# The last half's down-projection with one token range five groups ahead of the other

## The diff under test

It acts in the feed-forward block of layer 1, second half, alone (`apart`, hf 1). The order of the 16 groups becomes: pieces 0, 1 and 2 for both ranges, then pieces 3 to 7 for range 2, then pieces 3 to 7 for range 3. As pieces 3 to 7 are used twice, five groups apart, each gets a buffer of its own, in room that the up-projection has freed (`xnh` for two, the buffers of its weights for three, the last of which reaches into `sgf`). Piece 3 is asked for ahead of piece 2, then pieces 4 to 7; only piece 2 waits for a group of the down-projection. ScalarE makes the factor of range 2 after evicting group 11, that of range 3 after group 15.

```diff
+            self.apart = not norm_ahead
+            if self.apart:
+                self.groups[1] = [(dc, rr) for dc in range(3) for rr in range(2)] + [(dc, 0) for dc in range(3, 8)] + [(dc, 1) for dc in range(3, 8)]
...
+        def wd_tile(self, hf, dc):
+            return self.wd_late[dc - 3] if self.apart and hf == 1 and dc >= 3 else self.wd[dc % 2]
+
+        def wd_event(self, hf, dc):
+            return (self.wu_in[dc - 4], ("d", dc)) if self.apart and hf == 1 and dc >= 4 else (self.wd_in[dc % 2], (hf, dc))
+
         def load_wd(self, pool, hf, dc):
-            if dc >= 2:
+            e, k = self.wd_event(hf, dc)
+            if self.apart and hf == 1 and dc >= 3:
+                pool.wait_ge(self.up.sem, self.up[1, 21, 1])
+                if dc == 3:
+                    pool.wait_ge(self.wd_in[1].sem, self.wd_in[1][1, 1])
+                if dc == 7:
+                    pool.wait_ge(self.m.sem, self.m[1, 21])
+            elif dc >= 2:
                 pool.wait_ge(self.dn.sem, self.dn[hf, dc - 2, hf])
...
-                for dc in range(2, 8):
+                for dc in (3, 2, 4, 5, 6, 7) if self.apart and hf == 1 else range(2, 8):
                     self.load_wd(pool, hf, dc)
...
-                        m = pe.matmul(PS(self.dbank(i)), lhsT=self.wd[dc % 2][:, k, :], rhs=self.mT[:, k, rr * 512:(rr + 1) * 512], start=(k == 0), stop=(k == 21))
+                        m = pe.matmul(PS(self.dbank(i)), lhsT=self.wd_tile(hf, dc)[:, k, :], rhs=self.mT[:, k, rr * 512:(rr + 1) * 512], start=(k == 0), stop=(k == 21))
...
-                    if i % 2 == 0:
-                        pe.wait_ge(self.wd_in[dc % 2].sem, self.wd_in[dc % 2][hf, dc])
+                    if (dc, 1 - rr) not in self.groups[hf][:i]:
+                        e, k = self.wd_event(hf, dc)
+                        pe.wait_ge(e.sem, e[k])
...
-                    if i >= 14:
+                    if self.apart and hf == 1:
+
+                        if i in (11, 15):
+                            self.act_post_rstd(act, hf, 0 if i == 11 else 1)
+                    elif i >= 14:
                         self.act_post_rstd(act, hf, rr)
...
+        wd_late=[buf(f"wdl{i}", O + off, [22, 128], BF16) for i, off in enumerate(
+            (16 * KB, 16 * KB + 5632, 91 * KB, 91 * KB + 5632, 91 * KB + 2 * 5632))],
```

More of the change, by code:

```diff
@@ L870, in __init__ @@
             self.groups = [[(dc, rr) for dc in range(8) for rr in ((1, 0) if hf == 0 else (0, 1))] for hf in range(2)]
+            self.apart = not norm_ahead
+            if self.apart:
+                self.groups[1] = [(dc, rr) for dc in range(3) for rr in range(2)] + [(dc, 0) for dc in range(3, 8)] + [(dc, 1) for dc in range(3, 8)]
             self.wu_in = [dma_ev(n + f"wu{i}_in", [(hf, fc) for hf, fc in hfc if fc % 4 == i]) for i in range(4)]
-            self.wd_in = [dma_ev(n + f"wd{i}_in", [(hf, dc) for hf in range(2) for dc in range(8) if dc % 2 == i]) for i in range(2)]
+            self.wd_in = [dma_ev(n + f"wd{i}_in", [(hf, dc) for hf in range(2) for dc in range(8) if dc % 2 == i and not (self.apart and hf == 1 and dc > 3)]) for i in range(2)]
+            if self.apart:
+                for i in range(4):
+                    self.wu_in[i].plan([("d", 4 + i)])
             self.sqk = [(r, c) for r in (0, 1) for c in range(8)]
@@ L948, in load_wd @@
                 pool.wait_ge(self.dn.sem, self.dn[0, 6 + dc, 0])
-            pool.dma_start(out=self.wd[dc % 2].rearrange("p a b -> p (a b)"), in_=w_down_r[self.l][dc]).then_inc(*self.wd_in[dc % 2].inc((hf, dc)))
+            pool.dma_start(out=self.wd_tile(hf, dc).rearrange("p a b -> p (a b)"), in_=w_down_r[self.l][dc]).then_inc(*e.inc(k))
         def pool_add(self, pool, r, c):
```

## The computation

```
def rms_norm(x, g): return x * rsqrt(mean(x * x, axis=-1) + 1e-6) * g
def conv_ffn(xn, w_up, conv_w, conv_b, w_down):      # D_MODEL 1024, D_FF 2816
    h  = xn @ w_up                                   # (S, 2 * 2816)
    hc = conv_b + sum(pad(h)[:, j:j + S] * conv_w[j] for j in range(3))
    g, u = split(hc, 2)
    return (silu(g) * u) @ w_down
...
h = conv_ffn(rms_norm(x, ffn_norm_pre[l]), ffn_w_up[l], ffn_conv_w[l], ffn_conv_b[l], ffn_w_down[l])
x = x + rms_norm(h, ffn_norm_post[l])
```

## Where the time went without the edit

| what | before |
|---|---|
| time, median of 3 runs | 2256.53 us |
| lowest run | 2251.81 us |
| profiled execution: time of the run | 2263.88 us |
| profiled execution: span of the slowest core | 2261.7 us |
| spans of the eight cores | 2230.7 to 2261.7 us |
| TensorE matmuls, share of the span | 93% |
| VectorE / ScalarE / GpSimd | 55% / 50% / 26% |
| chain that ended last: down-projection matmuls (L1045) | 13% |

### Its profile

One profiled execution on the slowest core, in us unless ns is written; L12 is line 12 of the kernel. 1 busy time (PEld: TensorE's weight loads), 2 busy tenths in 40 slices (PEclk: granted clock), 3 DMA queues, 4 the chain that ended last, 5 costly groups with the idle time before them and its releaser, 6 DMA issues.

```text
span 2261.7 us, 35647 instructions; the slowest of 8 cores (2230.7 to 2261.7 us)
## 1 busy us (share of the span) xinstructions
PE 2094.4 (93%) x11568; PEld 984.7 (44%) x11568; DVE 1235.2 (55%) x1875; ACT 1133.3 (50%) x1674; POOL 580.8 (26%) x510
## 2 busy tenths in 40 slices
PE   5999999999999989999998889998878999999994
PEld 2334444444444434444444444555533444444442
DVE  3565666662368732886155645333327876169803
ACT  2554555554445543454344454668856554344421
POOL 2221111111235311543141211112114443044313
PEclk8778999999999999999999999999989999999997
DMA  9412031223224452463480000002042345335533
GB/s 204 94 18 39 11 48 14 44 38 66 75 58 83 82 86 49 93 122 71 82 165 1 1 1 2 2 1 39 2 115 71 58 77 92 67 82 114 89 54 99
DMA packets 70258, 141.75 MB, mean 63 GB/s; under 512 B 3136, under 2 KB 30528, under 8 KB 70080
## 3 DMA queue, kind: packets, MB, share of 16 engines
q0 software_dynamic: 47696, 94.51, 26.1%
q1 hardware_dynamic: 22384, 44.96, 6.1%
HBM read 217.19 MB, written 16.78 MB: 103 GB/s over the span
## 4 chain that ended last, share of the span: by engine, by line
PE 81%; DVE 7%; issue 4%; DMA 4%; POOL 2%; ACT 2%; DVEq 0%; POOLq 0%; ACTq 0%; SPq 0%
PE psum L1036 25%; PE psum L1045 13%; PE psum L713 7%; PE psum L1537 5%; PE psum L344 5%; PE psum L351 5%; PE psum L332 4%; PE psum L1513 3%; PE psum L1470 3%; PE psum L1484 2%; PE psum L1478 2%; DMA wvg<-a_w_in 1%; PE psum L996 1%; PE psum L387 1%; PE psum L1517 1%
## 5 line engine op out<-in xcount | busy, mean ns | idle before, releaser
L1036 PE MATMUL psum<-xnh,wu 128*128 128x512 bf16 x2816 | 610.7, 380 | 4.2 <-DMA wu<-w_up 4.1
L1036 PEld LDWEIGHTS psum<-xnh,wu 128*128 128x128 bf16 x2816 | 275.7, 98 | 338.1 <-issue 8.1
L1045 PE MATMUL psum<-mT,wd 128*128 128x512 bf16 x1408 | 318.5, 382 | 2.2 <-DMA wd<-w_down 2.2
L1622 ACT ACTIVATE pT<-psum 128x1024 bf16<-128x1024 f32 (+1 forms) x320 | 273.0, 898 | 85.5 <-PE psum L1513 57.0
L1131 ACT ACTIVATE acc<-psum,small 128x1022 f32<-128x1022 f32 (+1 forms) x176 | 211.5, 1203 | 119.4 <-PE psum L1036 99.1
L1220 DVE SCALAR_TENSOR_TENSOR acc<-psum,small,acc 128x1023 f32<-128x1023 f32 x176 | 225.5, 1281 | 78.6 <-ACT acc L1131 69.4
L979 POOL TENSOR_TENSOR mT<-sgf,acc 128x1024 bf16<-128x1024 bf16 x88 | 194.0, 2205 | 276.4 <-DVE acc L1223 276.4
L1223 DVE SCALAR_TENSOR_TENSOR acc<-psum,small,acc 128x1022 f32<-128x1022 f32 x176 | 225.5, 1281 | 18.4
L1045 PEld LDWEIGHTS psum<-mT,wd 128*128 128x128 bf16 x1408 | 138.7, 99 | 171.7 <-issue 10.0
L1537 PE MATMUL psum<-vaug,pT 128*128 128x129 bf16 x2176 | 180.2, 223 | 24.3 <-DVE accs L1696 24.2
L1537 PEld LDWEIGHTS psum<-vaug,pT 128*128 128x128 bf16 x2176 | 131.0, 99 | 69.6 <-issue 69.6
(11 more groups left out here) (155 smaller groups left out, 2597.7 us busy)
## 6 DMA issues: line engine op xcount, KB each, us to landing
wu<-w_up POOLq DMA_DIRECT2D x88, 512.0 KB, 6.2
wd<-w_down POOLq DMA_DIRECT2D x32, 704.0 KB, 7.2
xs<-xT SPq DMA_DIRECT2D x8, 2048.0 KB, 11.2
wvg<-a_w_in POOLq DMA_DIRECT2D x8, 1024.0 KB, 16.8
x_spill<-x SPq DMA_DIRECT2D x4, 2048.0 KB, 14.1
x<-x_spill SPq DMA_DIRECT2D x4, 2048.0 KB, 23.2
wqk<-a_w_in POOLq DMA_DIRECT2D x8, 512.0 KB, 7.5
wout<-a_w_out POOLq DMA_DIRECT2D x2, 2048.0 KB, 18.3
```

The costliest lines, as they stand in the source:

```text
L1036: m = pe.matmul(PS(bb + rr), lhsT=self.wu[ws][:, kc, j * 128:(j + 1) * 128], rhs=self.xnh[:, kc, rr * 512:(rr + 1) * 512], start=(kc == 0) ...
L1045: m = pe.matmul(PS(self.dbank(i)), lhsT=self.wd[dc % 2][:, k, :], rhs=self.mT[:, k, rr * 512:(rr + 1) * 512], start=(k == 0), stop=(k == 21))
L1622: act.activation(out=pT[i % 3][:, :, c0:512], in_=psum[:, i % 2 * 1024:i % 2 * 1024 + 1024].rearrange("p (a b) -> p a b", a=2)[:, :, c0:51 ...
```

## Timing with the edit

Change in run time: -0.36%.

The changed kernel takes 2240.26 us (median of 20 runs); the kernel before, 2250.65 us (median of 20 runs). Eight of the 20 runs of the kernel before (2309 to 2593 us) and two of the changed one (2342 and 2590 us) fell in a slower state of the chip and are left out of the ratio; without them the medians are 2248.9 and 2239.7 us. The ratio is 0.9964 with a 95% interval of 0.9954 to 0.9974: 0.36% faster, some 8.1 us of 2250 (5.9 to 10.4 by the interval). The forecast, 2250 from 2256.5, is a ratio of 0.9971. The 2256.5 was the median of only three runs (2251.81, 2256.53 and 2488.58 us); over 20 runs the kernel before comes out 6 us lower, and so the median of 2240 lies under the low end of the range, 2242, although the forecast difference, 6.3 us, is close to the measured one.

What follows compares the result with a forecast made beforehand. The prediction took the serial tail behind the last down-projection to set the end: 7.5 us gained less 1.2 us of waiting makes 6.3 us, from 2256.5 to 2250 us, range 2242 to 2257.

Steps and rivals of the forecast that it cites:

- 7.5 us off the path: Tail after the last matmul: VectorE begins range 3 near 2234.9 instead of 2242.4, a gain of 7.5 us.
- five scalings in one row of 6.29 us: Tail of the kernel before: two scalings of range 2, three of range 3, putting range 3's start near 2242.4.
- Five groups, some 25 us, forward: Last down-projection: range 2's statistics move that far ahead, so its scaling, adding and storing run beside TensorE's range 3 groups.
- 1.2 us of waiting: Group 4 of the down-projection: piece 2 of the weights lands near 2173.0 but is wanted at 2171.8.
- 5.2 us between their landings: Down-projection weights: later pieces land one each 5.2 us, 6 us or more ahead of their groups.
- The way to a slower kernel: Weights burst at one per 8.3 us: piece 7 at 2210.4 against 2201.5, TensorE stops 8.9 us, time 2258 us.

## Afterwards

### Why the prediction was right in its mechanism and where its sum was off

**The main cause.** The program ended with VectorE and GpSimd passing two ranges of 512 tokens in a row, after TensorE had stopped. The change finishes one of them while TensorE still works on the other. From the last down-projection matmul to the end the trace shows 30.4 us before and 21.95 us after, 8.4 us less (the other cores agree within 0.7 us), and the timed ratio is 0.9964, 0.9954 to 0.9974. That it is this and nothing that came with it was shown by taking the lead away alone: with the new order, the new buffers and the early weights kept, but the factor of range 2 made only after the last group, the tail was 33.9 us and the kernel 0.17% slower than before (1.0017, 1.0007 to 1.0027). The other way round, early weights with the old order of groups gave 1.0001 (0.9990 to 1.0011).

**"7.5 us off the path": right in kind, 0.8 us short, and by two errors that partly cancel.** The prediction reckoned the gain as range 3 starting earlier after the last matmul. It took the five scalings in one row of 6.29 us as equal, so that range 3 began at 2242.4 in the kernel before; the finer timeline has it at 2241.06. The start of range 3 thus moved, counted from the last matmul's end, from 9.73 to 3.52 us: 6.2 us, not 7.5. What was left out is that range 3 also passes faster: 14.89 us from its first scaling to its last add before (2241.06 to 2255.95), 12.77 us after. That is 2.1 us, and 6.2 + 2.1 = 8.3. The reason shows in the single rows of the trace: a scaling that runs beside a GpSimd add takes up to 1.75 us, one that runs alone 0.68. Before, GpSimd was still adding range 2's last pieces when VectorE began range 3, and the first three scalings took 5.1 us; after, GpSimd was idle and they took 2.96. With the factor of range 2 made two groups later than in the changed kernel just this came back: 4.51 us for the three, and a tail of 23.55 instead of 21.95 us.

The Trainium skill says on its page "SBUF — State Buffer", section "Who interferes with whom", that a VectorE instruction with two SBUF inputs contends with a GpSimd instruction that reads SBUF, as both the scaling and the add here do. The trace agrees that each slows the other: 0.68 to 1.75 us for the scaling, 1.26 to 1.71 for the add. The section calls the pair of ports that the two engines share "an exclusive lock"; taken as one instruction strictly after the other, that would make a pair cost 0.68 + 1.26 = 1.94 us, an estimate from these rows; the scalings in a row start 2242.73 - 2241.06 = 1.67 us apart, so the measured cost is somewhat less.

**"Five groups, some 25 us, forward" for range 2: too far, at no cost.** Range 2's last group moved by four places, from group 14 to group 10 (counted from 0), and its first scaling from 0.57 us before the last matmul's end (2230.76 against 2231.33) to 17.33 us before it (2197.22 against 2214.55): 16.8 us. The sum had no term for it, and VectorE and GpSimd need 12.75 us for range 2, so it still passes wholly beside TensorE's groups.

**"1.2 us of waiting" for piece 2 of the weights: this step failed.** It rested on piece 3 being asked for at about the moment groups 0 and 1 end, just ahead of piece 2, and on 5.2 us between their landings. GpSimd is free earlier: it issued piece 3 at 2140.5, right after its last product for `mT`, and piece 2 at 2144.0, when group 1 was done. Those 3.5 us were enough: piece 2 landed at 2153.7, group 4 began at 2154.8, and no core shows a wait for weights there. The 5.2 us came from taking 2 us off a landing time of 7.2, an estimate that no run isolates; the slowest core shows the same spacing (2148.5 and 2153.7), but three of the other cores show 3.4. Holding piece 3 back until group 1 was done brought a wait of 2.06 us on the slowest core and of 1.3 to 2.5 us on three more, and none on the other four, where piece 2 came sooner. So on the cores that would have waited the error was the time of issue; on the others the spacing was taken too long as well.

**The way to a slower kernel, a burst of six pieces landing one per 8.3 us, didn't come.** The last two pieces landed 3.4 us apart (2164.2 and 2167.6), on no core were two of the six more than 5.6 us apart, and piece 7 was there 17 us before its group.

**The sum.** 7.5 - 1.2 = 6.3 us was forecast; 8.3 - 0 is what the trace shows, 8.1 us what the ratio gives. The ratio's interval, 5.9 to 10.4 us, holds both sums; it is the tails that tell them apart. The absolute time, 2250, was worked from a median of three runs, 2256.5; over 20 runs that kernel's median is 2250.65, and the changed one's 2240.26.

### What to carry to other kernels

Where a program ends in a serial pass over the last results, order the last matmul groups so that one part's statistics close early; the lead needed is what the pass over that part takes on all engines, here 12.75 us for VectorE and GpSimd together. Of the two leads tried, counted from one range's first scaling to the other's, 20.9 us was more than enough, and 10.9 us left a tail 1.6 us longer; none in between was run. Count a tail from the last matmul's end, not from the spans: 16.8 of the 25.2 us between the two spans here had nothing to do with the change. And when weights are moved into a burst, look at when the issuing engine becomes free, since the first one that is wanted had just about 1 us in hand.

### What the hardware showed that was not expected

A short wait of TensorE can cost more than itself. In the kernel with piece 3 held back TensorE stood still for 2.06 us on the slowest core. Its granted clock was 1.00 of full speed before and during the wait, fell to 0.50, the lower of its two levels (1.2 against 2.4 GHz), when the matmuls had begun again, and was back at 1.00 by 2167.2:

```profile
2155.40:2160.20 4.80, 4.80 (x24) 1.00 1.04 161
2160.60:2162.60 2.00, 0.00 (x0) 1.00 0.89 163
2162.60:2163.80 1.20, 1.18 (x6) 1.00 1.04 216
2163.80:2167.20 3.40, 3.40 (x10) 0.50 1.05 215
2167.20:2169.00 1.80, 1.80 (x10) 1.00 1.11 228
2169.00:2174.00 5.00, 5.00 (x24) 1.00 1.04 213
```

(Stretches of the slowest core: length, TensorE's busy time and matmuls, granted clock, DMA share, GB/s.) Group 4 took 6.59 us instead of 4.91, and the statistics matmuls around it, 4.96 us apart elsewhere, lay 2169.05 - 2160.18 = 8.87 us apart: 3.9 us lost for 2.06 us of waiting. The two cores that waited 2.2 and 2.5 us lost 4.1 and 4.2 us over the down-projection (84.8 and 84.9 us instead of 80.7), with the same fall to 0.50; the core that waited 1.3 us lost 1.4 us, and no matmul of its down-projection slowed.

The weights don't land at one spacing. In the changed kernel the landings of the six pieces asked for last lie 5.2, 3.4, 3.4, 3.8 and 3.4 us apart on the slowest core, and 3.1 to 5.6 us apart over all eight; no run here shows what sets it.
